# One of three v rows of tile 0 summed on VectorE beside the routings of tiles 1 to 3

**Trace summary.** The page is one execution under the profiler, slowest core; times in us unless marked ns, Lnnn a source line. Parts: engine busy times, 40 slices in busy tenths (PEclk is TensorE's granted clock), DMA queues, the critical chain, the costliest instruction groups (busy, mean ns, idle before and its releaser), DMA issues.

```text
span 4280.6 us, 37017 instructions
## 1 busy us (share of the span) xinstructions
PE 3290.1 (77%) x11151; PEld 1764.5 (41%) x11151; DVE 2581.3 (60%) x5819; ACT 1051.6 (25%) x2832; POOL 2292.8 (54%) x2218
## 2 busy tenths in 40 slices
PE   5988667499779878884788876786697688779666
PEld 1437335355346434652344433342253244235222
DVE  0336336389879557874777758557546646745654
ACT  1223132122125212331444321211211121121111
POOL 0013000477766556565655664666666766666674
PEclk8999878799989888997898987998998999889888
DMA  8243331899999899889877897999999999999997
GB/s 302 107 152 124 111 113 67 335 334 322 338 344 376 311 338 333 288 305 358 321 268 280 315 383 259 371 369 354 375 368 365 367 374 363 359 381 368 360 347 281
DMA packets 387273, 1303.95 MB, mean 305 GB/s; under 512 B 42771, under 2 KB 47147, under 8 KB 386052
## 3 DMA queue, kind: packets, MB, share of 16 engines
q0 software_dynamic: 308080, 1120.70, 70.5%
q1 hardware_dynamic: 75142, 170.27, 10.8%
q10 hardware_dynamic: 3856, 10.62, 0.7%
HBM read 1270.70 MB, written 35.05 MB: 305 GB/s over the span
## 4 chain that ended last, share of the span: by engine, by line
PE 29%; DVE 14%; POOL 12%; issue 12%; DMA 11%; ACT 2%; another core or an unknown queue 1%; SPq 1%; DVEq 0%; ACTq 0%; POOLq 0%
PE PS L2173 16%; DMA ubuf<-in_peer_u,idx 8%; POOL vbuf L2051 7%; POOL ubuf L2048 6%; DVE ubuf L2220 5%; PE PS L1817 3%; PE PS L2541 3%; DMA wq<-in_peer_wq 1%; PE PS L1499 1%; PE PS L1435 1%; PE PS L2538 1%; DVE yacc L2202 1%; DMA ubuf<-in_peer_u,idx_s 1%; PE PS L1471 1%
## 5 line engine op out<-in xcount | busy, mean ns | idle before, releaser
L2173 PE MATMUL PS<-vbuf,diag 128*128 128x512 f32 x3612 | 1848.5, 654 | 510.2 <-ACT diag L2123 240.2
L2051 POOL DMA_INDIRECT vbuf<-in_peer_v,idx x1024 | 1084.2, 1059 | 826.8 <-PE PS L2173 470.5
L2173 PEld LDWEIGHTS PS<-vbuf,diag 128*128 128x128 f32 x3612 | 711.0, 209 | 1393.8 <-issue 1066.3
L2048 POOL DMA_INDIRECT ubuf<-in_peer_u,idx x1024 | 1070.7, 1046 | 388.2 <-issue 296.7
L2220 DVE SCALAR_TENSOR_TENSOR ubuf<-ubuf,PS 128x1024 f32<-128x1024 f32 x544 | 663.3, 1220 | 637.4 <-DMA ubuf<-in_peer_u,idx 500.6
L2220 DVE SCALAR_TENSOR_TENSOR ubuf<-ubuf,h2e 128x1024 f32<-128x1024 f32 x512 | 622.1, 1221 | 267.1 <-DMA ubuf<-in_peer_u,idx 257.5
L2138 ACT ACTIVATE dots<-dots 128x2 f32<-128x2 f32 x528 | 107.1, 203 | 2097.9 <-DVE ubuf L2220 1270.0
L1817 PEld LDWEIGHTS PS<-h2T,wq 128*128 128x128 f32 x2304 | 293.8, 193 | 125.2 <-issue 118.9
L1817 PE MATMUL PS<-h2T,wq 128*128 128x128 f32 x2304 | 299.2, 277 | 25.4 <-issue 12.1
L2123 ACT ACTIVATE diag<-ident,dots 128x128 f32<-128x128 f32 x903 | 312.4, 386 | 13.0 <-remote 7.2
L481 PE MATMUL PS<-w_in_sb,hT 128*128 128x512 f32 (+1 forms) x512 | 201.9, 553 | 3.7 <-DVE hT L506 2.7
(11 more groups left out here) (445 smaller groups left out, 3454.3 us busy)
## 6 DMA issues: line engine op xcount, KB each, us to landing
wq<-in_peer_wq SPq DMA_DIRECT2D x12, 2048.0 KB, 26.3
ubuf<-in_peer_u,idx POOLq DMA_INDIRECT x1024
vbuf<-in_peer_v,idx POOLq DMA_INDIRECT x1024
w_in_sb<-in_w_in SPq DMA_DIRECT2D x7, 2048.0 KB, 18.8
wst<-in_w_in SPq DMA_DIRECT2D x7, 2048.0 KB
wada<-in_w_ada SPq DMA_DIRECT2D x6, 2048.0 KB, 19.0
sh<-pre_scratch SPq DMA_DIRECT2D x12, 768.0 KB, 5.8
wout<-in_w_out SPq DMA_DIRECT2D x2, 4096.0 KB, 40.7
```

The source lines that it names most:

```text
L2048: pool.indirect_dma_start(out=g["ubuf"][:, c % RU, :], out_offset=None, in_=d["peer_u"][0], in_offset=bass.IndirectOffsetOnAxis(ap=at, axi ...
L2051: pool.indirect_dma_start(out=g["vbuf"][:, c % RV_, :], out_offset=None, in_=d["peer_v"][0], in_offset=bass.IndirectOffsetOnAxis(ap=at, ax ...
L2173: last = pe.matmul(PS[:, h, :], g["diag"][:, (at - 1) % DIAGS, :], g["vbuf"][:, c % RV_, h * 512:(h + 1) * 512], start=(n == 0), stop=(n = ...
```

**Timings so far.**

- time, median of 3 runs: 4282.99 us (4274.47 to 4294.56)
- profiled execution, its own time: 4282.4 us
- span of the profiled execution: 4280.6 us
- granted TensorE clock, mean of the span: 0.891
- busy: PE / VectorE / ScalarE / GpSimd: 77% / 60% / 25% / 54%
- HBM traffic: 1303.95 MB moved, 305 GB/s over the span

**Task.**

```python
qh = (xb @ w_q).reshape(PEER_BLOCK, PEER_HEADS, 2, PEER_HALF)
sc = jnp.einsum('thpd,hpnd->thpn', qh, sub_keys).astype(F32)
s1, i1 = lax.top_k(sc[:, :, 0], PEER_TOPK)
s2, i2 = lax.top_k(sc[:, :, 1], PEER_TOPK)
...
top_s, pos = lax.top_k(cand_s, PEER_TOPK)
eidx = jnp.take_along_axis(cand_i, pos, axis=-1)
gate = jax.nn.softmax(top_s, axis=-1)
u = jnp.take(u_tab, eidx, axis=0)
act = jax.nn.gelu(jnp.einsum('thkd,td->thk', u, xb).astype(F32), approximate=False)
coef = (gate * act).astype(xb.dtype)
vv = jnp.take(v_tab, eidx, axis=0)
return jnp.einsum('thk,thkd->td', coef, vv)
```

**Patch.** The table `EVERY` gets one more entry: from slot 0 to slot 114 each slot whose number is divisible by 3 is summed by VectorE. `on_dve` leaves out the first nine slots of a tile, so these are slots 9, 12, ..., 114 of tile 0, 36 in number. Slots from 115 on are as before. All waits and counts are derived from `on_dve`.

```diff
 PROJECT_AT, DELTA_AT, ATTEND_AT, ROUTE_AT = 115, 221, 334, 477
-EVERY = ((PROJECT_AT, DELTA_AT, 4, (0, 1, 2)), (DELTA_AT, ATTEND_AT, 4, (0,)), (ATTEND_AT, NSLOT * FRONT, 3, (0,)))
+EVERY = ((0, PROJECT_AT, 3, (0,)), (PROJECT_AT, DELTA_AT, 4, (0, 1, 2)), (DELTA_AT, ATTEND_AT, 4, (0,)), (ATTEND_AT, NSLOT * FRONT, 3, (0,)))
```

**Forecast.** VectorE was taken to bound the stretch after 900 us: 33.4 us added less 20.7 us idle is 12.7 us, with about 4 us of waits 17 us above 4283, so 4300 us, range 4280 to 4325.

**Outcome.** The kernel needs nearly the same time, 0.32% more.

| | before | changed |
|---|---|---|
| median | 4282.53 us | 4297.47 us |
| lowest to highest | 4271.86 to 4296.86 | 4281.43 to 4310.53 |
| runs | 27 | 27 |
| profiled execution, own time | 4282.4 us | 4281.41 us |
| span of the profiled execution | 4280.6 us | 4279.7 us |

The ratio is 1.0032, 95% interval 1.0022 to 1.0042: slower by 15 us, 9 to 18 us by the interval. The profiled execution of the changed kernel happens to be as fast as the fastest of its 27 runs. So the traces are compared stretch by stretch, and not by their ends.

What follows compares the result with a forecast made beforehand.

Steps and rivals of the forecast that it cites:

- Step 1: Before 900 us: about 10 moved rows, 13 us of VectorE work, fall into 46.6 us of idle time, free.
- Step 2: After 900 us: 26 rows add 33.4 us to VectorE, 20.7 us of idle time is left, 12.7 us too much.
- waits that would stay: After 900 us: some VectorE waits on gathered rows remain despite the added work, about 4 us.
- Step 3: Tile 0's slots 9 to 114: 92 us freed on TensorE buy little, since VectorE decides there.
- strongest counter-case: After 900 us: v gathers no longer waiting for TensorE run ahead, saving some 12 us, to 4271 us.
- Step 4: From 1300 us on: the DMA share is 0.97 again, so a delay isn't won back.

**Why the prediction was right.**

**The outcome.** 4300 us was predicted, 17 us slower, with a range of 4280 to 4325 us. Measured were 4297.47 us against 4282.53 us: 15 us slower, ratio 1.0032, within the half per cent that had the largest chance.

**The main cause.** While the routings of tiles 1 to 3 run beside the slots (a slot is one gathered u row and one gathered v row for each token of a tile), VectorE does the dot products and the top-16 searches and sets the pace. In slots 40 to 112 it was busy for 221.1 of 240.8 us. The 24 v rows moved there are 24 x 1285 ns = 30.8 us; its busy time rose by 29.4 us, 12.0 us of it went into idle time, and the stretch became 17.4 us longer, in one profiled execution of each kernel. When VectorE got the same 36 multiply-adds on unrelated data, with every v row still summed by TensorE, the kernel was slower by the same ratio: 1.0032, 4298.26 us against 4283.91 us. When the rows were moved but VectorE's operations were cut to 8 of 1024 columns, it took 4280.85 us, ratio 0.9999.

**Step 1, the first slots are free: right as far as the traces show.** The prediction put 10 rows into the idle time before 900 us at no cost. VectorE summed 10 moved rows before slot 40 began, and slots 0 to 40 took 143.7 us instead of 143.1 us. The DMA share was 0.98 in both, and VectorE had 65 us idle before and 54 us after. With the multiply-adds added and no row moved they took 143.2 us. With the rows moved and VectorE's operations cut to 8 columns they took 137.3 us, at a DMA share of 1.01: so TensorE's relief may be worth some microseconds in these slots, which VectorE's added time then takes back. One execution doesn't tell this from scatter.

**Step 2, added time less idle time: the right sum, with two terms off that offset each other by luck.** The prediction had 33.4 us of added work after 900 us, 20.7 us of idle time, and about 4 us of waits that would stay, so 16.7 us of loss. Slots 40 to 112 show 29.4 us added and 12.0 us of idle time used, with 7.7 us staying. The idle time used was taken 4.7 us too high and the added work 4.0 us too high. Part of the latter is the cut: the prediction counted 26 rows from 900 us on; in the trace there are 28 of them, 2 before slot 40, 24 in slots 40 to 112 and 2 after. The 4 us for waits that stay had no row behind them; 7.7 us stayed.

**Step 3, TensorE's relief buys little: right.** The moved rows took 92 of 285 recorded matmul passes out of slots 40 to 112 (24 rows have 96 passes; a few records are missing from a trace). The v matmuls there, before and then after:

```profile
L2173 PE MATMUL PS<-vbuf,diag 128*128 128x512 f32 x285 | 144.5, 646 | 26.8 <-ACT diag L2123 24.1 <-issue 2.7
```

```profile
L2173 PE MATMUL PS<-vbuf,diag 128*128 128x512 f32 x193 | 113.7, 728 | 65.9 <-ACT diag L2123 65.6 <-issue 0.4
```

Their idle time grew from 26.8 to 65.9 us, nearly all of it waits for diagonals, which come behind VectorE's dot products. Relief alone, with the moved rows' operations cut to 8 columns, left the stretch at 242.4 us against 240.8 us. The prediction's strongest counter-case, in which v gathers that wait for TensorE starve VectorE and the kernel would come to 4271 us, did not happen. Its premise was read over too long a stretch: of the 39.8 us that v gathers waited for TensorE between 800 and 1150 us, only 7.1 us lie in slots 40 to 112. The two kinds of gathers there, in the kernel before, and the u gathers in the changed one:

```profile
L2051 POOL DMA_INDIRECT vbuf<-in_peer_v,idx x74 | 95.3, 1288 | 29.6 <-issue 22.5 <-PE PS L2173 7.1
L2048 POOL DMA_INDIRECT ubuf<-in_peer_u,idx x73 | 93.9, 1286 | 22.2 <-issue 22.2
```

```profile
L2048 POOL DMA_INDIRECT ubuf<-in_peer_u,idx x74 | 96.7, 1307 | 28.0 <-issue 22.6 <-DVE ubuf L2220 5.4
```

The u gathers began to wait for VectorE to free its buffers, 5.4 us with one row in three moved and 26.2 us with two in three, which fits an engine that sets the pace.

**Step 4, the delay isn't won back: right for the median, its reason weak and not tested.** The prediction held that a delay isn't won back because the DMA share is 0.97 from 1300 us on. That row covers 100 us: over slots 112 to 221 of the kernel before the share is 0.92, and over slots 221 to 336 0.88. In the profiled executions slots 112 to 221 took 391 to 395 us in the changed kernel and in all four variants of it against 397.0 us before, so 2 to 6 us less; whether that is scatter or a small give-back stays open. It is small against the delay, and the medians show 15 us.

**A rival from the Trainium skill.** The Trainium skill, GPSIMD Engine Reference, section "Key points", says that GpSimd shares its SBUF interfaces with VectorE, with contention when VectorE's instruction has two SBUF inputs. By that rule the added multiply-adds could hold up GpSimd's gathers. The v gathers' mean did rise in slots 40 to 112, from 1288 to 1352 ns. But one-input reduces in place of the multiply-adds, with no row moved, gave 1343 ns and the same loss (ratio 1.0045, interval 1.0028 to 1.0061), and two-input multiply-adds with no row moved gave 1277 ns and the same loss. The 74 gathers x 64 ns are 4.7 us on an engine that is idle for 62 of 258 us. The runs here don't tie the loss to it.

**Occupancy by stretch.** The Trainium skill, Perfetto Trace Analysis, section "Identifying the Most-Contended Engine", takes the occupancy of VectorE as a fair measure of how close it is to its limit. This trace agrees once the figure is taken for the stretch: the whole-span figure of 60% says that VectorE has room, while in slots 40 to 112 it was 221.1 / 240.8 = 92% busy, and with two of three rows moved 280.25 / 284.45 = 99%.

**What to carry to other kernels.**

Price a move between engines in the stretch where it acts: added busy time there, less the idle time that the receiving engine can really use, which was 12 of 19.7 us here for one row in three. A share of the whole span (60% for VectorE) says nothing of a stretch at 92%. And cut traces by units of work, not by time: the two profiled executions ended 0.9 us apart, and only the cut by slots showed the 17.4 us. For the same reason read a counter-case from the stretch where it would act: the waits it rested on lay mostly outside.

**What the runs showed of the hardware that was not expected.**

- TensorE's granted clock fell where TensorE had less to do. In slots 40 to 112 it was a mean of 0.93 with 205.6 of 240.8 us busy, 0.84 with 178.7 of 258.3 us busy, and 0.72 with 145.8 of 284.5 us busy, so a growing part of the time was at 1.2 instead of 2.4 GHz. The mean v matmul pass went from 646 to 728 ns: 92 of 285 recorded passes gone are 32%, and the busy time fell by 21% (144.5 to 113.7 us). No loss here goes with it: with 8-column operations the clock was 0.87 and the stretch 242.4 us, with VectorE's added time and no row moved it was 0.91 and the stretch 262.0 us.
- A VectorE reduce of 128x1024 to 128x8 took 1220 ns, little less than the multiply-add's 1285 ns; a multiply-add of 128x8 took 227 ns.
- Two kernels that differ only outside a stretch of 115 slots took 401.2 and 412.7 us for it in their profiled executions, with 1416 matmuls in both, at a granted clock of 0.90 and 0.88. Whether the clock made the difference or followed from it stays open.
